# Expert down rows requested by GpSimd on its own queue, gate and up columns by SyncE on the first

### Which function is being tuned?

```python
def swiglu(h, w_gate, w_up, w_down):
    return (jax.nn.silu(h @ w_gate) * (h @ w_up)) @ w_down

def moe_swiglu(h, w_router, we_gate, we_up, we_down):
    ...
    for e in range(N_EXPERTS):
        out = out + comb[:, e:e + 1] * swiglu(t, we_gate[e], we_up[e], we_down[e])
    return out.reshape(shp)
```

### What does the change do?

All expert down rows are requested by GpSimd, on its own queue, each with the waits of its slot; SyncE is left with the gate and up columns. The down rows of the experts land on semaphores of their own (`m_land`), those of the first layer on `d_land` as before. GpSimd's first request waits for the end of attention, and it reads the experts' numbers itself.

```diff
--- before.py
+++ after.py
@@ -108,8 +108,11 @@
 
 class Down:
 
-    def __init__(self, n, slot, uses):
-        self.n, self.slot, self.uses, self.before = n, slot, uses, n - 1
+    def __init__(self, n, slot, uses, expert=False):
+        self.n, self.slot, self.uses, self.before, self.expert = n, slot, uses, n - 1, expert
+
+    def land(self, dense, experts):
+        return experts if self.expert else dense
 
 
 def d0(g):
@@ -117,7 +120,7 @@
 
 
 def d1(j, k, i=0):
-    return Down(j * STEPSE + i * 2 + (D_MOE + k), k % 2, j * (STEPSE // 2) + i + (D_MOE // 2 + k // 2 + 1))
+    return Down(j * STEPSE + i * 2 + (D_MOE + k), k % 2, j * (STEPSE // 2) + i + (k // 2 + 1), True)
 
 def backbone(nc, x, c, ctx_in, c_ctx, w_mod, b_mod, g_mix, g_ffn, g_final, w_in, conv_w, pool_w,
              pool_scale, w_out, w_gate, w_up, w_down, w_qkv, rpb, w_na, w_router, we_gate, we_up,
@@ -256,6 +259,7 @@
         rpb_land = sem("rpb_land"); z_land = sem("z_land"); bias_land = [sem("bias_land0"), sem("bias_land1")]
         gu_land = [[sem(f"gu_land{slot}{half}") for half in range(2)] for slot in range(2)]
         d_land = [sem("d_land0"), sem("d_land1")]
+        m_land = [sem("m_land0"), sem("m_land1")]
         gf_land = sem("gf_land"); out_land = sem("out_land")
         consts = sem("consts"); act_pace = sem("act_pace"); p_self = sem("p_self")
         col_tr = sem("col_tr", "pe"); cols = sem("cols", "dve"); sil_done = sem("sil_done", "act"); sil_zero = sem("sil_zero", "dve")
@@ -422,65 +426,30 @@
 
             ge = we_gate[0].rearrange("e (k p) (j c) -> e j p k c", p=P, c=UC)
             ue = we_up[0].rearrange("e (k p) (j c) -> e j p k c", p=P, c=UC)
-            de = we_down[0].rearrange("e (j f p) n -> e j p f n", p=P, f=2)
-
-            def load_down(u, src):
-                sp.wait_ge(d_lo, u.before + C)
-                sp.dma_start(raw_d[:, u.slot, :, :], src).then_inc(d_land[u.slot], 16)
-
-            def load_wide_gu(k, e):
-
-                sp.wait_ge(x_up, C + k // 2)
-                load_cols(gu1(k, WIDE), (ge, ue)[k % 2][e, k % STEPSE // 2])
-
-            def load_wide_down(k, e):
-                sp.wait_ge(d_used, d1(WIDE, k - 1).n + C)
-                load_down(d1(WIDE, k), de[e, k % STEPSE])
-
-            def load_main(j, e, skip=0):
-
-                with sp.Fori(0, PAIRS - 1 - skip) as i:
-                    for k in (2 + 2 * skip, 3 + 2 * skip):
-                        load_cols(gu1(k, j, i), (ge, ue)[k % 2][e, i + (1 + skip)])
-                        load_down(d1(j, k - 2, i), de[e, i * 2 + (k - 2)])
-
-            def load_cross(j, e_next, e_cur):
-
+
+            def load_units(j, e):
                 for k in range(2):
-                    load_cols(gu1(STEPSE + k, j), (ge, ue)[k][e_next, 0])
-                    load_down(d1(j, STEPSE - 2 + k), de[e_cur, STEPSE - 2 + k])
-
-            for k in range(2):
-                load_cols(gu1(k, 0), (ge, ue)[k][0, 0])
-            load_main(0, 0)
+                    load_cols(gu1(k, j), (ge, ue)[k][e, 0])
+                with sp.Fori(0, PAIRS - 1) as i:
+                    for k in (2, 3):
+                        load_cols(gu1(k, j, i), (ge, ue)[k % 2][e, i + 1])
+
+            load_units(0, 0)
             sp.wait_ge(r_jobs, C + 1)
             over = sp.value_load(jint[0:1, JOBS:JOBS + 1], min_val=0, max_val=OVER)
             e = sp.value_load(jint[0:1, 1:2], min_val=0, max_val=NE - 1)
-            load_cross(0, e, 0)
-            for k in range(2, STEPSE, 2):
-                for u in (k, k + 1):
-                    load_wide_gu(u, e)
-                for u in (k - 2, k - 1):
-                    load_wide_down(u, e)
+            for k in range(2):
+                load_cols(gu1(k, 1), (ge, ue)[k][e, 0])
             e_next = sp.value_load(jint[0:1, 2:3], min_val=0, max_val=NE - 1)
-            for u in (STEPSE, STEPSE + 1):
-                load_wide_gu(u, e_next)
-            for u in (STEPSE - 2, STEPSE - 1):
-                load_wide_down(u, e)
-            for k in (2, 3):
-                load_cols(gu1(k, WIDE + 1), (ge, ue)[k % 2][e_next, 1])
-            for k in (0, 1):
-                sp.wait_ge(d_used, d1(WIDE + 1, k - 1).n + C)
-                load_down(d1(WIDE + 1, k), de[e_next, k])
-            load_main(2, e_next, 1)
+            for k in range(2, STEPSE + 2):
+                sp.wait_ge(x_up, C + k // 2)
+                load_cols(gu1(k, WIDE), (ge, ue)[k % 2][e if k < STEPSE else e_next, k % STEPSE // 2])
+            with sp.Fori(0, PAIRS - 1) as i:
+                for k in (2, 3):
+                    load_cols(gu1(k, WIDE + 1, i), (ge, ue)[k % 2][e_next, i + 1])
             with sp.Fori(0, over + (NE - 3)) as j:
-                e_cur = sp.value_load(jint[0:1, bass.ds(j + 2, 1)], min_val=0, max_val=NE - 1)
                 e = sp.value_load(jint[0:1, bass.ds(j + 3, 1)], min_val=0, max_val=NE - 1)
-                load_cross(j + 2, e, e_cur)
-                load_main(j + 3, e)
-            e_last = sp.value_load(jint[0:1, bass.ds(over + (NE - 1), 1)], min_val=0, max_val=NE - 1)
-            for k in range(STEPSE - 2, STEPSE):
-                load_down(d1(over + (NE - 1), k), de[e_last, k])
+                load_units(j + 3, e)
             sp.wait_ge(gu_lo, gu1(STEPSE - 2, over + (NE - 1)).n * 2 + (C + 2))
             sp.dma_start(gfin, g_final.rearrange("(o d) -> o d", o=1).to_broadcast([P, D])).then_inc(gf_land, 16)
             for tt in range(TT):
@@ -559,6 +528,35 @@
             pool.memset(acc[:, :, :], 0.0).then_inc(acc_zero, 1)
 
 
+            de = we_down[0].rearrange("e (j f p) n -> e j p f n", p=P, f=2)
+
+            def load_down(u, src):
+                pool.wait_ge(d_lo, u.before + C)
+                pool.dma_start(raw_d[:, u.slot, :, :], src).then_inc(m_land[u.slot], 16)
+
+            def load_downs(j, e):
+                with pool.Fori(0, PAIRS) as i:
+                    for k in range(2):
+                        load_down(d1(j, k, i), de[e, i * 2 + k])
+
+            pool.wait_ge(t_pv, C + AT)
+            load_downs(0, 0)
+            pool.wait_ge(r_jobs, C + 1)
+            over = pool.value_load(jint[0:1, JOBS:JOBS + 1], min_val=0, max_val=OVER)
+            e = pool.value_load(jint[0:1, 1:2], min_val=0, max_val=NE - 1)
+            e_next = pool.value_load(jint[0:1, 2:3], min_val=0, max_val=NE - 1)
+            for k in range(STEPSE + 2):
+                if k >= 2:
+                    pool.wait_ge(d_used, d1(WIDE, k - 1).n + C)
+                load_down(d1(WIDE, k), de[e if k < STEPSE else e_next, k % STEPSE])
+            with pool.Fori(0, PAIRS - 1) as i:
+                for k in (2, 3):
+                    load_down(d1(WIDE + 1, k, i), de[e_next, i * 2 + k])
+            with pool.Fori(0, over + (NE - 3)) as j:
+                e = pool.value_load(jint[0:1, bass.ds(j + 3, 1)], min_val=0, max_val=NE - 1)
+                load_downs(j + 3, e)
+
+
         @block.scalar
         def _(act):
             credits(act, "act")
@@ -576,7 +574,7 @@
                 hi_half(u, 1, dst)
 
             def hi_down(u):
-                act.wait_ge(d_land[u.slot], u.uses * 16)
+                act.wait_ge(u.land(d_land, m_land)[u.slot], u.uses * 16)
                 if isinstance(u.n, int) and u.n < 2:
                     act.wait_ge(gu_used, C + (4, W_FFN)[u.n])
                 else:
```

### What does the profiler show before the change?

One profiled execution on the slowest core, in us unless ns is written; L12 is line 12 of the kernel. 1 busy time (PEld: TensorE's weight loads), 2 busy tenths in 40 slices (PEclk: granted clock), 3 DMA queues, 4 the chain that ended last, 5 costly groups with the idle time before them and its releaser, 6 DMA issues.

```text
span 1927.1 us, 26295 instructions
## 1 busy us (share of the span) xinstructions
PE 1852.7 (96%) x9825; PEld 1494.5 (78%) x9825; DVE 1332.5 (69%) x1280; ACT 1045.9 (54%) x900; POOL 44.0 (2%) x46
## 2 busy tenths in 40 slices
PE   4999999999999999979999999999999999999996
PEld 2678777777788898768877777888888888888884
DVE  4444654445455545768876668889898898998995
ACT  3222433344433445547665557677676776776763
POOL 0000021000000001200000000000000000000000
PEclk8999999999999999989999999999999999999998
DMA  9653398785863444258967779999999999998992
GB/s 323 224 203 109 134 321 306 267 284 200 283 210 133 142 169 142 53 218 313 380 224 263 267 258 355 380 327 381 351 359 363 329 386 351 349 373 321 389 346 77
DMA packets 271965, 523.23 MB, mean 272 GB/s; under 512 B 32258, under 2 KB 78016, under 8 KB 271872
## 3 DMA queue, kind: packets, MB, share of 16 engines
q1 hardware_dynamic: 270656, 517.91, 75.5%
q0 software_dynamic: 1216, 4.02, 0.5%
HBM read 516.83 MB, written 5.04 MB: 271 GB/s over the span
## 4 chain that ended last, share of the span: by engine, by line
PE 89%; DVE 4%; DMA 2%; issue 2%; ACT 1%; SPq 1%; DVEq 1%; POOL 0%; ACTq 0%
PE pg L1614 18%; PE pg L1616 17%; PE pg L1615 17%; PE py L1614 9%; PE py L1616 8%; PE py L1615 8%; PE turn_mix L1602 2%; PE py L1922 2%; PE turn_mix L1985 1%; DVE lo_gu L930 1%; PE turn_mix L1946 1%; PE turn_mix L1609 1%; SPq L418 1%; PE py L1960 1%; DMA raw_gu<-in_w_mod_dram 1%
## 5 line engine op out<-in xcount | busy, mean ns | idle before, releaser
L930 DVE TENSOR_TENSOR lo_gu<-raw_gu,hi_gu 128x2048 fp32r<-128x2048 f32 x302 | 680.9, 2289 | 230.1 <-ACT hi_gu L571 229.3
L571 ACT ACTIVATE hi_gu<-raw_gu 128x2048 fp32r<-128x2048 f32 x302 | 564.8, 1908 | 155.6 <-DMA raw_gu<-in_w_ff_up_dram 74.1
L1614 PE MATMUL pg<-hi_gu,a_hi 128*128 128x512 f32 x1256 | 503.0, 401 | 8.5 <-issue 3.6
L1616 PE MATMUL pg<-lo_gu,a_hi 128*128 128x512 f32 x1256 | 491.5, 391 | 0.0
L1615 PE MATMUL pg<-hi_gu,a_lo 128*128 128x512 f32 x1256 | 490.5, 391 | 0.0
L938 DVE TENSOR_TENSOR lo_d<-raw_d,hi_d 128x2048 fp32r<-128x2048 f32 x134 | 306.3, 2286 | 85.3 <-ACT hi_d L586 85.3
L586 ACT ACTIVATE hi_d<-raw_d 128x2048 fp32r<-128x2048 f32 x134 | 256.2, 1912 | 181.5 <-PE py L1616 115.6
L1614 PEld LDWEIGHTS pg<-hi_gu,a_hi 128*128 128x128 f32 x1256 | 236.3, 188 | 74.4 <-issue 25.5
L1616 PEld LDWEIGHTS pg<-lo_gu,a_hi 128*128 128x128 f32 x1256 | 236.2, 188 | 51.5
L1615 PEld LDWEIGHTS pg<-hi_gu,a_lo 128*128 128x128 f32 x1256 | 236.6, 188 | 46.6 <-issue 0.5
L1614 PE MATMUL py<-hi_d,hT 128*128 128x512 f32 x624 | 247.2, 396 | 5.0 <-DVE lo_d L938 5.0
(11 more groups left out here) (315 smaller groups left out, 1715.5 us busy)
## 6 DMA issues: line engine op xcount, KB each, us to landing
raw_gu<-in_we_gate_dram SPq DMA_DIRECT2D x224, 512.0 KB, 5.5
raw_gu<-in_we_up_dram SPq DMA_DIRECT2D x224, 512.0 KB, 6.3
raw_d<-in_we_down_dram SPq DMA_DIRECT2D x112, 1024.0 KB, 6.8
raw_gu<-in_w_mod_dram SPq DMA_DIRECT2D x96, 512.0 KB, 5.8
raw_gu<-in_w_ff_gate_dram SPq DMA_DIRECT2D x44, 512.0 KB, 7.4
raw_gu<-in_w_ff_up_dram SPq DMA_DIRECT2D x44, 512.0 KB, 8.6
raw_d<-in_w_ff_down_dram SPq DMA_DIRECT2D x22, 1024.0 KB, 10.4
raw_gu<-in_w_qkv_dram SPq DMA_DIRECT2D x40, 512.0 KB, 4.6
```

The costliest lines, as they stand in the source:

```text
L571: act.activation(dst[:, 4 * h:4 * h + 4, :], raw_gu[:, u.raw_slot, 4 * h:4 * h + 4, :], ACT.Copy).then_inc(gu_hi, 1)
L930: dve.tensor_tensor(lo_[:, k, :], raw_gu[:, u.raw_slot, k, :], hi_[:, k, :].bitcast(F32), ALU.subtract).then_inc(gu_lo, 1)
L1614: pe.matmul(dst, a[0], b[0], start=first, stop=False)
L1616: return pe.matmul(dst, a[0], b[1], start=False, stop=last)
```

### How long did it take before?

| | |
|---|---|
| measured time, median of 3 | 1931.31 us (1931.22 to 1931.42) |
| the profiled execution's own time | 1928.88 us |
| its span in the profile | 1927.1 us |
| busy: TensorE, VectorE, ScalarE, GpSimd | 1852.7, 1332.5, 1045.9, 44.0 us |
| HBM read over the span | 516.83 MB |
| first queue (SyncE) | 517.91 MB, 75.5% of 16 engines' span |
| GpSimd's queue | 4.02 MB, 0.5% of 16 engines' span |

### Faster or slower?

Change in run time: +0.69%.

The changed kernel takes 1945.57 us (median of 4, 1942.88 to 1946.03) against 1931.37 us (median of 4): ratio 1.0069, 95% interval 1.0054 to 1.0084. It is slower by 14.2 us. The profiled execution took 1946.03 us, its span is 1944.4 us.

A forecast was written before the change was run, and what follows sets the result against it. The prediction took TensorE to bound the kernel where the change acts. From 1931.3 us it took 1 us saved and added 2.5 us for GpSimd's requests, giving 1932.8; it forecast 1932.5 us, range 1928 to 1944.

The forecast's parts named there:

- within 0.2%: Outcome for the whole kernel: time within 0.2% of the kernel before, chance 0.60; faster 0.08, slower 0.32.
- the term for what the change removes: Second expert: down rows no longer wait behind gate and up columns; frees little per load, counted as 1 us saved.
- the load at 1001.88 us: Second expert, one of the chain's two loads: starts at a TensorE release, so the new queue can't start it sooner.
- the two in the chain of before: Second expert's only loads in the chain, 5.22 and 5.38 us; each to pay 1.0 to 1.5 us more.
- Steady experts: 1200 to 1800 us: TensorE busy 600.00 of 600.00 us, so work landing earlier cannot shorten them; DVE and ScalarE have slack.
- The saving of at most 2.85 us of idle time: 975 to 1190 us, second expert: TensorE lacks 2.85 us of 215, the most to be saved; 1 us counted.
- The price of GpSimd's request: GpSimd's own request path: 1 to 2 us more per load; about 2.5 us for two loads in the second expert's chain.
- The strongest other way: Second expert's fourteen loads each pay 1 us or more, or queues slow steady experts' DMA: 1944 us; slower overall 0.32.

### Why was the prediction wrong?

The prediction was 1932.5 us (its sum gives 1932.8), within a range of 1928 to 1944, with "within 0.2%" the likeliest; the kernel took 1945.57 us, 0.69% slower (0.54 to 0.84).

**The main cause.** In the old kernel one engine requested everything in one order, and while it stood at the wait for a down slot it also kept 2 MB of gate columns from being requested. At the end of the second job (the one in which TensorE also reads the raw tiles) that protected the down rows that ScalarE, and behind it TensorE, needed first. With two requesters the gate columns go out at 1148.44 us, as soon as their slot is free, and the down unit follows at 1150.36 us. It took 8.76 us to ScalarE's start, where it had taken 4.73 us. It happened again 28 us later (7.82 us in place of 5.38 us). The end stretch, from the last raw gate and up product of the second job to the gather that the third job makes for the next one, grew by 11.70 us. The start stretch, from the last gather of the first job to that product, grew by 2.97 us, for the reverse reason: there the first two down rows go out early (from 990.48 us, where it had been 1001.88 us) and share the engines with the up columns that TensorE needs first, which landed after up to 14.83 us where it had been 10.5.

Two runs show the cause. With GpSimd's queue kept and the old order put back at both ends of the second job, the ratio fell from 1.0069 to 1.0022, and the end stretch from 135.93 to 128.17 us (124.23 before the change). With everything on the first queue and only the new order adopted there, the kernel took 1943.62 us, ratio 1.0066, and the down units took 8.06 and 7.97 us to land; part of that run's loss is its own, since its two down requests also went out 1.8 and 2.5 us later after the same event. The order at the end alone, put back, gave 1.0036. The order at the start alone, put back, gave 1.0075 (1.0057 to 1.0092), no gain in the time; only its trace has the start stretch 2.04 us shorter.

**The step that failed** is the term for what the change removes. It was put at a saving of 1 us, because "in the second expert the request goes out when TensorE has read the raw rows, on either queue" (its second expert is the second job). The only cost in the sum was that of GpSimd's own request; what the freed requests would meet was put at nothing. That looked only at the transfers that were moved. The ones that stayed, the gate and up columns, were freed of the waits that had stood between them, and at the end of the job they began to compete: 11.70 us in place of nothing. The step was not true of all moved transfers either. The prediction said of the load at 1001.88 us that it starts at a TensorE release, "so the new queue can't start them sooner"; but the new code leaves out that wait for the first two down rows, and the first of them went out 23.5 us after the first job's last gather where it had been 36.7 us. With the wait put back in two runs, the start stretch was 164.30 and 164.39 us in their traces, against 166.43 us. The profile of before held the sign: SyncE requested down rows at 1145.09 us, with its second request behind a wait for TensorE, and gate columns at 1152.36 us, right behind that. The load that came to cost most was not one of the two in the chain of before: it ended a wait of 7.08 us of ScalarE, and TensorE's stall of 1.48 us behind it stood in the chain as "issue".

**Steady experts: right.** The prediction held that they have no gaps that a change in the requests could touch. A job there took 123.52 us before and 123.53 us after (from the gather at 1376.44 to that at 1499.96 us, and from 1392.90 to 1516.43 us), with TensorE busy throughout and DMA at 0.97 of its time (0.98 before). Queue sharing cost nothing there; down rows landed after 7.0 us (median from 1230 to 1880 us) where it had been 6.8.

**The saving of at most 2.85 us of idle time: not seen.** From 975 to 1190 us TensorE was idle for 10.70 us, where it had been 2.85.

**The price of GpSimd's request: smaller than predicted, and not the main term.** Ten transfers in the quiet middle of the second job took 5.2 us (median) where the old queue took 4.8, and GpSimd's request takes 0.71 us where SyncE's took 0.37. The prediction had 1.0 to 1.5 us for each of two loads in the chain, 2.5 us in all. In the run with the old order restored, the first of them was requested 0.7 us later after the same event and landed as fast (5.23 us, 5.22 before), and the second was requested about 0.6 us later and landed 0.2 us faster (5.19 us, 5.38 before): some 1.1 us for both. The load in front of the end stretch's first stall, which wasn't counted, paid 1.0 us (request 0.49 us later, landing another 0.5 us), and TensorE's stall behind it was 2.5 us in place of 1.5. The ten loads in the middle of the job paid without cost: from the third to the last raw gate and up product were 97.39 us before (1031.29 to 1128.68 us), and 97.41 after (1036.04 to 1133.45 us). The Trainium skill, "DMA: Bandwidth & Descriptors", section "SWDGE vs HWDGE vs iDMA", calls the hardware path faster to set up than GpSimd's, and these numbers agree.

**The strongest other way named the wrong mechanism.** It had the fourteen loads of the second job paying 1 us each, or less DMA throughput, at 1944 us. Neither cost time: the middle of the job kept its time, and so did the steady experts. That its time lay near the measured one is chance.

**A cost left out: the clock.** Of the 11.70 us, 7.60 are idle time and 4.10 are added busy time of TensorE, at a lower granted clock (0.96 over the stretch, 1.00 before). After the stall of 6.00 us matmuls started 0.43 us apart for 5.9 us (granted clock 0.50), then 0.23 us apart (1.00). At the start of the second job, the wait of 2.13 us for up columns was followed by 64 products of raw tiles in 5.35 us (granted clock 0.72 from 1011 to 1017 us), where the same 64 take 3.45 to 3.66 us elsewhere in both traces.

**Sharing between queues.** The Trainium skill, "DMA: Bandwidth & Descriptors", section "Issuing engines are not separate DMA queues", says that transfers interleave on the same 16 engines whichever engine started them, and that issuing from more engines saves only the issue time. The traces agree: with the order restored, a down unit that GpSimd had requested 0.15 us ahead of gate columns still took 8.49 us, where a lone one takes 5.2 us.

**Left open.** About 0.2% (ratio 1.0022) stays with the order restored. In that run's trace the end stretch is 3.94 us longer than before the change and the start stretch 0.84 us. The 0.84 us fit the request that came 0.7 us later; of the 3.94 us some 1.4 fit the later requests and landings of two loads, and the rest fits the 8.49 us. Holding the gate columns until the down rows had landed did shorten those landings to 5.3 to 6.0 us, but the columns then came late, TensorE's idle time stayed (5.39 us against 5.52), and the ratio was 1.0030 (1.0018 to 1.0042). No run measured the two parts apart.

### What carries over to other kernels?

A single request queue with waits in it is also a priority list: a wait for one buffer holds back the bulk transfers written behind it, and that may be what makes the next needed buffer land in 4.7 us and not in 8.8. Before splitting a queue, list what each request, moved or left, was waiting for only by its place, ask when it will go out once free, and what it will meet there. Look at the changeovers between stages, where buffers are empty and waits are exposed, not at the steady stages or at median landing times.

### What was not expected of the hardware?

- A stall can cost more than its length. After 6.00 us without work TensorE ran at its lower clock level for 5.9 us of matmuls (0.43 us apart in place of 0.23); over the stretch 7.60 us of added idle time came with 4.10 us of added busy time.
- Stalls of like length were not followed by the same clock. At the same place a stall of 2.5 us was followed by a granted clock of 1.00 in the run with the old order restored, and by 0.68 (over 5.35 us) in the run that also waited for the landings.
- The same order of requests did less harm within one queue than across two. On one queue, a down unit requested behind 2 MB of up columns cost no time at the start of the second job (stretch 162.48 us, 163.46 before; the slowest of the gate and up columns landed after 11.2 us). On two queues, in the same order of requests, the last up columns took 14.83 us and the stretch 166.43 us.
